# The last w_down block split into two PSUM banks, with its closing chain done in halves

### Which function is being tuned?

```python
D_MODEL, SEQ, D_FF, RMS_EPS = 2048, 512, 5632, 1e-6

def rms_norm(x, g):
    y = x * lax.rsqrt(jnp.mean(x * x, axis=-1, keepdims=True) + RMS_EPS)
    return y * g

def reference(x, ...):
    ...                     # S5 mixer, windowed attention, gated merge
    x = x + merged @ w_o[l]
    h2 = rms_norm(x, norm2_g[l])
    x = x + (jax.nn.silu(h2 @ w_gate[l]) * (h2 @ w_up[l])) @ w_down[l]
    return rms_norm(x, normf_g)
```

### What was edited?

The last block `d1` goes into two PSUM banks of 256 columns. Each unit is streamed first for its left half, then for its right. In the last pair, ScalarE evicts the left half while TensorE streams the right one, and two transposes of the left half stand after the second k tile of the right half. VectorE evicts the right half. Each half is turned, added and squared by itself. The squares are summed one tile of 64 columns at a time into one 64-column region, and the square root reads that PSUM region with the scale and the epsilon as its arguments. The products for the squares of `d0` move from behind `turn d1` to ahead of the last pair of `d1`, and a root on one column stands in ScalarE's list there. The gain of the right eight tiles is applied after both halves are added.

```diff
          "turn b0", "fix1 4-8", "b1:1-2", "y1", "l0:0-1", "turn b1", "l0:1-2"]
 ORDER += ["turn l0"] + chain(["a0", "a1"]) + ["turn a1"] + chain(["o0", "o1"]) + ["turn o1"]
 _ff = chain([f"F{n}" for n in range(FFN)])
-ORDER += [_ff[0], "norm2"] + _ff[1:] + [f"turn F{FFN - 1}"] + chain(["d0", "d1"]) + ["turn d1", "out"]
+ORDER += [_ff[0], "norm2"] + _ff[1:] + [f"turn F{FFN - 1}", "d0:0-11", "d1:0-1", "turn d0", "d1:1-10", "squares", "d1:10-11",
+                                        "ends", "out"]
 
 
 UNITS, INDEX, BLOCK, BEGUN = [], {}, {}, {}
...
         xhi_ready, xlo_ready, xg_ready = sem("xhi_ready"), sem("xlo_ready"), sem("xg_ready")
         sqk_ready, sqk_added, k_done, tile_done = sem("sqk_ready"), sem("sqk_added"), sem("k_done"), sem("tile_done")
         u_out, u_scaled, own_out, zeroed = sem("u_out"), sem("u_scaled"), sem("own_out"), sem("zeroed")
+        half_done, half_seen = sem("half_done"), sem("half_seen")
         sq_ready, ssq_done, var_ready = sem("sq_ready"), sem("ssq_done"), sem("var_ready")
         root_ready, rs_ready, r2_ready, cols_done, col_ready = (sem("root_ready"), sem("rs_ready"), sem("r2_ready"),
                                                                 sem("cols_done"), sem("col_ready"))
...
             return (tmp if of is None else of)[:, 0:n * 4 * HP].rearrange("p (n q w) -> p n q w", q=2, w=2 * HP)
 
         entry = tmp[:, 2 * TOK * MO - 2 * HP * MO:].rearrange("p (m w) -> p m w", w=2 * HP)
+        def quarter(tile, i):
+
+            return tile.rearrange("p (e i) t -> p e i t", e=2)[:, :, 2 * i:2 * i + 2, :]
+
+        def turned_half(i):
+
+            return turn[(BLOCK["d1"] + i) % 2][:, :].rearrange("p (e i t) -> p e i t", e=2, t=TOK)[:, :, 2 * i:2 * i + 2, :]
+
         block = ctx.enter_context(nc.Block())
 
 
...
                 elif step == "y1":
                     act.wait_ge(y_arg, 1)
                     run(g_v[:, :, :], g_v[:, :, :], ACT.Tanh, scale=GELU_C).then_inc(y_tanh, 1)
-                elif step in ("norm2", "out"):
-                    act.wait_ge(var_ready, 2 if step == "norm2" else 3)
+                elif step == "squares":
+                    act.wait_ge(col_ready, 1)
+                    run(col[:, 6:7], col[:, 5:6], ACT.Sqrt)
+                elif step == "out":
+                    act.wait_ge(ssq_done, 3)
+                    run(r2[:, 0, :], side[2][:, 0:TOK], ACT.Sqrt, scale=1.0 / D, bias=col[:, 5:6]).then_inc(root_ready, 1)
+                elif step == "ends":
+                    nb = BLOCK["d1"]
+                    act.wait_ge(half_done, 1)
+                    act.wait_ge(turned, nb - 1)
+                    run(g_sb[nb % 2][:, 0:256], acc[nb % 2][:, 0:256], ACT.Copy, scale=0.5).then_inc(g_ready, 1)
+                    for i in range(2):
+                        act.wait_ge(half_seen, i + 1)
+                        run(quarter(sq[:, 8:16, :], i), quarter(x1[:, 8:16, :], i), ACT.Square).then_inc(sq_ready, 1)
+                elif step == "norm2":
+                    act.wait_ge(var_ready, 2)
                     run(r2[:, 0, :], r2[:, 0, :], ACT.Sqrt).then_inc(root_ready, 1)
                 elif kind == "turn":
                     job, n = rest, int(rest[1:])
...
                     v.scalar_tensor_tensor(zz[:, :, :], g_v[:, :, :], 1.0, y_v[:, :, :], ALU.add, ALU.mult
                                            ).then_inc(zz_ready, 1)
                     dve.wait_ge(zz_ready, 1)
-                elif step in ("norm2", "out"):
-                    last = step == "out"
-                    dve.wait_ge(ssq_done, 3 if last else 2)
+                elif step == "norm2":
+                    dve.wait_ge(ssq_done, 2)
                     mine(v.tensor_reduce(sum_sq[:, :], side[2][:, 0:4 * TOK].rearrange("p (k t) -> p t k", t=TOK), AX.X,
                                          ALU.add))
                     v.tensor_scalar(r2[:, 0, :], sum_sq[:, :], 1.0 / D, EPS, ALU.mult, ALU.add
                                     ).then_inc(var_ready, 1)
-                    dve.wait_ge(root_ready, 3 if last else 2)
+                    dve.wait_ge(root_ready, 2)
                     mine(v.reciprocal(r2[:, 0, :], r2[:, 0, :]))
-                    if last:
-                        for i in range(2):
-                            part = slice(8 * i, 8 * i + 8)
-                            v.tensor_tensor(xo[:, part, :], xo[:, part, :],
-                                            r2[:, 0:1, :].to_broadcast([P, 8, TOK]), ALU.mult).then_inc(out_ready, 1)
-                    else:
-                        v.tensor_copy(r2[:, 1, :], r2[:, 0, :]).then_inc(r2_ready, 1)
-                        dve.wait_ge(cols_done, 1)
-                        v.tensor_copy(col[:, 3:4], side[3][:, 0:1]).then_inc(col_ready, 1)
+                    v.tensor_copy(r2[:, 1, :], r2[:, 0, :]).then_inc(r2_ready, 1)
+                    dve.wait_ge(cols_done, 1)
+                    v.memset(col[:, 5:6], EPS)
+                    v.tensor_copy(col[:, 3:4], side[3][:, 0:1]).then_inc(col_ready, 1)
+                elif step == "ends":
+                    nb = BLOCK["d1"]
+                    for i in range(2):
+                        if i:
+                            dve.wait_ge(units_done, len(UNITS))
+                            v.tensor_scalar(g_sb[nb % 2][:, 256:512], side[0][:, 0:256], 0.5, None, ALU.mult
+                                            ).then_inc(g_ready, 1)
+                        dve.wait_ge(turned, nb + 1 + i)
+                        mine_x = quarter(x1[:, 8:16, :], i)
+                        v.tensor_tensor(mine_x, mine_x, turned_half(i), ALU.add).then_inc(half_seen, 1)
+                    dve.wait_ge(half_seen, 2)
+                    mine(v.tensor_tensor(xo[:, 8:16, :], x1[:, 8:16, :], gain(2, 8, 8), ALU.mult))
+                elif step == "out":
+                    dve.wait_ge(root_ready, 3)
+                    mine(v.reciprocal(r2[:, 0, :], r2[:, 0, :]))
+                    for i in range(2):
+                        part = slice(8 * i, 8 * i + 8)
+                        v.tensor_tensor(xo[:, part, :], xo[:, part, :],
+                                        r2[:, 0:1, :].to_broadcast([P, 8, TOK]), ALU.mult).then_inc(out_ready, 1)
                 elif kind == "turn" and rest[0] not in "qg":
                     job, n = rest, int(rest[1:])
                     seen = turned_block(job)
...
                     elif job[0] == "d":
                         v.tensor_tensor(eight(x1, 8 * n), eight(x1, 8 * n), seen, ALU.add).then_inc(read_dve, 1)
                         dve.wait_ge(*turn_read(BLOCK[job]))
-                        mine(v.tensor_tensor(xo[:, 8 * n:8 * n + 8, :], x1[:, 8 * n:8 * n + 8, :], gain(2, 8 * n, 8), ALU.mult))
+                        mine(v.tensor_tensor(xo[:, 0:8, :], x1[:, 0:8, :], gain(2, 0, 8), ALU.mult))
 
 
         @block.tensor
...
                     for j in range(UK):
                         k = UK * i + j
                         for e, u in enumerate(us):
-                            if us[1] == len(UNITS) - 1 and j:
-                                pe.wait_ge(last_here[e][j - 1], 16)
                             rows = slice(64 * e, 64 * e + 64)
                             ins = mm(acc[nb % 2][rows, :], still[job[0]][:, k, :], k_tiles(ring[PLACE[u]], NB)[:, j, :],
                                      start=k == 0, stop=k == kt - 1)
                     ins.then_inc(units_done, 2)
 
-            def add_squares(job):
-
-                n, last = int(job[1:]), job[0] == "d"
+            def add_squares(n):
+
                 if n == 0:
-                    take(2, var_ready, 3 if last else 2)
-                pe.wait_ge(sq_ready, (2 if last else 0) + n + 1)
+                    take(2, var_ready, 2)
+                pe.wait_ge(sq_ready, n + 1)
                 for h in range(2):
                     k0 = 8 * n + 4 * h
                     ins = mm(side[2][:, 0:4 * TOK], ones[:, :], sq[:, k0:k0 + 4, :].rearrange("p k t -> p (k t)"),
                              start=k0 == 0, stop=k0 == 12)
                 return ins
+
+            def last_squares(tiles):
+
+                for k in tiles:
+                    ins = mm(side[2][:, 0:TOK], ones[:, :], sq[:, k, :], start=k == 0, stop=k == 15)
+                return ins
+
+            def flip_half(i):
+
+                nb = BLOCK["d1"]
+                pe.wait_ge(g_ready, nb + 1 + i)
+                pe.wait_ge(*turn_read(nb - 2 + i))
+                for j in range(2):
+                    ins = flip(turned_half(i)[:, :, j, :], g_sb[nb % 2][:, 256 * i + P * j:256 * i + P * j + P], ident[:, :])
+                ins.then_inc(turned, 1)
+
+            def stream_last(i0, i1):
+
+                nb, n = BLOCK["d1"], DEPTH_OF["d"] // UK
+                if i0 == 0:
+                    take(0, turned, nb + 2)
+                    pe.wait_ge(g_ready, nb - 1)
+                for i in range(i0, i1):
```

(49 more changed lines are left out.)

### Where does the old version spend its time?

How to read it: one execution, slowest core, us unless ns; L and a number is a source line. 1 busy time by engine, 2 the same in 40 slices (tenths; PEclk the granted TensorE clock), 3 DMA queues, 4 the chain that set the end, 5 groups by cost and what they waited for, 6 DMA issues and landing times.

```text
span 735.1 us, 7262 instructions; the slowest of 8 cores (726.8 to 735.1 us)
## 1 busy us (share of the span) xinstructions
PE 584.9 (80%) x2999; PEld 267.7 (36%) x2999; DVE 200.3 (27%) x415; ACT 107.0 (15%) x191; POOL 22.9 (3%) x35
## 2 busy tenths in 40 slices
PE   9999999999969488998986676666676675757575
PEld 7788846635424222332222222222222222212122
DVE  4987411599999511010000000000000000000002
ACT  5554431333130000010100000000000000000001
POOL 0000002042010000000000000000000000000000
PEclk9999999999988678888879999999999999999999
DMA  8999989999999999999999999999999999999981
GB/s 218 292 267 348 332 292 323 338 340 338 341 331 341 335 326 340 344 341 342 331 343 340 346 341 333 340 341 338 342 331 340 340 346 342 323 343 342 341 258 45
DMA packets 45328, 236.62 MB, mean 322 GB/s; under 512 B 6480, under 2 KB 15824, under 8 KB 18544
## 3 DMA queue, kind: packets, MB, share of 16 engines
q1 hardware_dynamic: 44224, 233.85, 95.0%
q10 hardware_dynamic: 864, 1.72, 0.8%
q0 software_dynamic: 208, 0.59, 0.4%
HBM read 235.56 MB, written 0.52 MB: 321 GB/s over the span
## 4 chain that ended last, share of the span: by engine, by line
DMA 50%; PE 33%; DVE 13%; SPq 1%; issue 1%; ACT 1%; DVEq 0%
DMA ring<-w_U 29%; DMA ring<-w_d 19%; PE acc L982 19%; PE side L918 5%; DVE tmp L145 3%; PE turn L918 3%; PE acc L918 3%; DVE own L146 2%; DMA w_raw<-w_u 2%; DVE own L148 2%; PE turn L1141 1%; PE side L1074 1%; DVE power L329 1%; DVE b_tmp L330 1%; PE side L1060 1%
## 5 line engine op out<-in xcount | busy, mean ns | idle before, releaser
L982 PE MATMUL acc<-ring,xg 128*64 128x512 f32 x1024 | 254.4, 644 | 73.7 <-DMA ring<-w_U 73.1
L982 PEld LDWEIGHTS acc<-ring,xg 128*64 128x64 f32 x1024 | 81.8, 146 | 227.6 <-issue 226.4
L982 PE MATMUL acc<-ring,m_t 128*64 128x512 f32 x352 | 88.3, 647 | 42.0 <-DMA ring<-w_d 40.5
L886 DVE SCALAR_TENSOR_TENSOR s_c<-s_b,turn 128x256 f32<-128x256 f32 x11 | 4.6, 421 | 237.4 <-ACT s_b L607 237.4
L982 PEld LDWEIGHTS acc<-ring,m_t 128*64 128x64 f32 x352 | 29.8, 147 | 99.2 <-issue 97.5
L891 DVE TENSOR_TENSOR x<-x,turn 128x512 f32<-128x512 f32 x2 | 1.4, 688 | 129.5 <-PE turn L1141 129.5
L982 PE MATMUL acc<-ring,mrg 128*64 128x512 f32 x128 | 34.1, 700 | 1.5 <-DVE mrg L876 1.5
L530 ACT ACTIVATE g_sb<-acc 128x512 f32<-128x512 f32 x9 | 5.4, 595 | 189.8 <-PE acc L982 189.8
L530 ACT ACTIVATE g_sb<-acc,col 128x512 f32<-128x512 f32 x11 | 7.6, 687 | 172.4 <-PE acc L982 170.9
L658 DVE TENSOR_TENSOR w_low<-w_raw,wk_hi 128x1024 fp32r<-128x1024 f32 x16 | 19.6, 1226 | 18.5 <-ACT wk_hi L481 16.4
L918 PE MATMUL side<-wk_hi,xk_hi 128*128 128x512 f32 x64 | 20.2, 392 | 0.6 <-ACT wk_hi L481 0.5
(11 more groups left out here) (203 smaller groups left out, 526.7 us busy)
## 6 DMA issues: line engine op xcount, KB each, us to landing
ring<-w_G SPq DMA_DIRECT2D x44, 1024.0 KB, 33.6
ring<-w_U SPq DMA_DIRECT2D x44, 1024.0 KB, 34.1
ring<-w_d SPq DMA_DIRECT2D x42, 1024.0 KB, 34.0
ring<-w_g SPq DMA_DIRECT2D x32, 1024.0 KB, 12.2
ring<-w_o SPq DMA_DIRECT2D x16, 1024.0 KB, 24.8
ring<-w_q SPq DMA_DIRECT2D x8, 1024.0 KB, 19.3
ring<-w_b SPq DMA_DIRECT2D x8, 1024.0 KB, 17.9
ring<-w_a SPq DMA_DIRECT2D x8, 1024.0 KB, 19.0
```

The source lines that it names most:

```text
L982: ins = mm(acc[nb % 2][rows, :], still[job[0]][:, k, :], k_tiles(ring[PLACE[u]], NB)[:, j, :], start=k == 0, stop=k == kt - 1)
```

### What were the times without the change?

| | before |
|---|---|
| median of three runs | 743.06 us |
| profiled execution | 736.85 us |
| its span on the slowest core (core 3) | 735.1 us |
| spans of the eight cores | 726.8 to 735.1 us |
| TensorE busy | 584.9 us (80%) |
| VectorE / ScalarE busy | 200.3 / 107.0 us |
| DMA, mean over the span | 322 GB/s |
| DMA in the chain that ended last | 50%, TensorE 33%, VectorE 13% |
| chain on core 3 behind the last product (start us, us) | eviction 725.59, 0.61; turn 726.24, 0.67; add 727.00, 0.70; squares on ScalarE 727.72, 0.64; sum 728.41, 1.15; root 730.33, 0.26; reciprocal 730.62, 0.56; scaling of the first half 731.21, 0.69 |

### What happened to the run time?

New time over old: 1.0036, so close to no change.

Over 20 runs of each on one chip the changed kernel took 743.71 us (median) and the kernel before 740.91 us. The ratio is 1.0036, with a 95% interval of 1.0024 to 1.0047. Three of the 20 runs of the changed kernel and two of the kernel before took over 760 us; the medians have them in, the ratio leaves such slow runs out. The change makes the kernel slower by about a third of a per cent.

The account below looks back on a forecast made before the run. TensorE, not memory, was taken to bound the closing stretch. The stream ending 2.8 us later, less 1.0 us saved behind it, made the kernel about 1.8 us longer; 743.5 us was predicted, range 736 to 752.

Parts of the forecast that it names:

- TensorE, not the memory, is the limit in the last stretch: Last two pairs of d1: 32 records run back to back in 7.10 us, so anything queued there moves the end.
- The eight products cost about 2.3 us: Squares of the first eight tiles, ahead of the last pair: 16 records, each loading 128x128 ones, estimated at 2.3 us.
- The stream ends 2.8 us later: End of the last block's products: 2.3 us for early squares, about 0.3 first-half flip, 0.2 allowed for the last two pairs.
- the two transposes of the left half: Inside the last pair's stream: the first half's flip adds about 0.3 us.
- 256-column products in place of 512-column ones: Last two pairs: same columns streamed, record cost close to half of the present 0.22 us; 0.2 us allowed.
- Behind it the new tail saves 1.0 us: From the stream's end to the end of the reciprocal: about 4.6 us instead of 5.6, without reduction and scaling.
- Each set of four squares: Behind the stream, on TensorE: about 1.2 us for four squares of the first half, 1.3 for the later four.
- 1.8 us more forecast: Whole kernel: stream end 2.8 us later less 1.0 saved behind it, about 1.8 us longer, 0.2%.
- The way to slower, 256-column products at 0.2 us a record: All eleven pairs of the last block: 6.4 us a pair, 70.4 instead of 60.6, no memory waits, about 754 us.

### Why was the prediction right in direction and size, and which terms were off?

Three words for what follows. A pair is two units of weights that TensorE streams together; the last block has eleven. The tail is the time from the end of TensorE's last wait for weights, ahead of the last pair but one, to the start of the final scaling. The kernels ran on three chips: the result on the first, where the change's ratio to the kernel before is 1.0036 (1.0024 to 1.0047), the experiments on a second and a third, each beside the kernel before.

**Main cause, shown.** The kernel got slower because the products that sum the first eight tiles' squares were moved ahead of the last pair. There TensorE works back to back and sets the end, and they cost 1.93 us of it. In the kernel before they ran behind the transposes, while VectorE added and ScalarE squared, and were not on the path. With those products alone moved to an earlier pair, where TensorE waits for weights (second chip), the kernel took 730.43 us, 0.9985 of the kernel before (0.9972 to 0.9998). The whole change (third chip) took 732.22, ratio 1.0027 (1.0016 to 1.0038). With the products made twice in the place where the change has them (second chip) it took 734.96 us, ratio 1.0045 (1.0029 to 1.0062). The tail, on cores that ran it at full granted clock, went 12.55, 14.31, 16.11 us in that order, against 12.88 before.

**"TensorE, not the memory, is the limit in the last stretch": held, with less slack than supposed.** In the kernel before, the 32 records of the last two pairs ran in 7.10 us without a wait. But with the products moved away, the left half of the last pair took 2.05 us instead of 1.88, and the 1.93 us removed gave back 1.76. On another core of that run twelve records of this half took 1.29 us and the next three 1.05 at full clock: the last pieces of weights came late. So on the core compared 0.17 of the 1.93 us would have gone to waiting in any case.

**"The eight products cost about 2.3 us": 1.93. This is the term that was sized wrong.** It was built from 0.13 us for a record that streams one column, plus 0.03 us of streaming for 64. That is 16 x 0.16 = 2.6 us and not 2.3; the 0.13 alone gives 2.1. A record of 64 columns came every 0.12 us (1.93 / 16), and the 16 additional ones of the run with the products made twice every 0.11 (1.78 / 16), no slower than with one column. So the 64 streamed columns added nothing. That the load of the 128 columns of ones sets the pace is my reading; in the timeline of the whole change on the third chip, core 1, the loads fill 1.86 of the 2.00 us of these 16 records. The Trainium skill's page "TensorE: Matmul & The Clock Gate", section "LDWEIGHTS (loading the stationary operand)", puts a load at its number of columns divided by 1.2, in ns, which makes an estimate of 107 ns for 128 columns. The 111 and 121 ns a record measured here are 4 and 13% above it.

**"The stream ends 2.8 us later": 2.66.** The parts are 1.93 for the products, 0.37 for the two transposes of the left half (0.3 was forecast), and about 0.33 for 256-column products in place of 512-column ones (0.2 was forecast): the pieces of the two pairs ran in 7.43 us (1.95, 1.73, 1.88, 0.86, 1.01) instead of 7.10. The chain also starts 0.04 later. The sum came out near because the first term was forecast too high and the other two too low.

**"Behind it the new tail saves 1.0 us": 1.20.** From the end of the products to the final scaling it took 4.45 us instead of 5.65. Each set of four squares was 1.10 to 1.12 us where 1.2 and 1.3 were forecast. The net on core 3, the one compared, was 14.31 - 12.89 = 1.42 us against 1.8 forecast.

**The time: 1.8 us more forecast; 2.8 measured on the first chip (medians 743.71 and 740.91), 1.3 on the third (732.22 and 730.9).** The ratios 1.0036 (1.0024 to 1.0047) and 1.0027 (1.0016 to 1.0038) overlap. That the forecast of 743.5 us lies 0.2 from the 743.71 measured is luck: it does not follow from the working, which gives 744.9 from the median of the three runs known then (743.06 + 1.8), and the median of the kernel before over 20 runs was 2.15 us lower than that of the three.

By the trace the tail accounts for 1.4 us at full granted clock. The profiled execution of the changed kernel on the first chip had 0.81 or less in the last stretch of six cores, and tails of 16.6 to 17.9 us on five of them; the profiled execution of the kernel before had 1.00 there. One die of that execution was at 0.78 to 0.80 long before, between 480 and 660 us, in code that the change doesn't touch. So the change is not shown to bring the lower clock about. Whether it explains the larger difference on that chip stays open. The same page of the Trainium skill, section "Seeing it yourself", tells of a peak-current limit that holds a whole die at 13/16 of the clock when three or more of its cores run dense matmuls. The 0.81 in the last stretch of all four cores of that die agrees with the level. On the other die two cores ended at 0.81 and two at 1.00, and on the third chip all eight cores of the same kernel streamed the same matmuls with clocks of 0.91 to 0.94 between 480 and 660 us and no die at 0.81. There the traces do not agree with it.

**The way to slower, 256-column products at 0.2 us a record: did not come.** 16 records took 1.95 us, 0.12 each, and TensorE still waited for weights ahead of the pairs. With the split undone and the rest kept (second chip), the tail was 15.7 to 16.9 us on six cores instead of 14.31, part of it from a lower granted clock; at full clock it would be 15.1, an estimate, so the split earns 0.8 us there. By the time alone, ratio 1.0037 (1.0022 to 1.0051), that run is not told apart from the whole change. With the split kept and the squares summed behind the stream much as before, the tail was 12.77 us against 12.88, and the time level with the kernel before (ratio 0.9991, 0.9977 to 1.0005).

**What the change spends once more.** Four squares of the left half stand in TensorE's queue ahead of the right half's transposes, which could have started 0.5 us earlier. With the two exchanged, the tail was 13.93 us instead of 14.31 on the cores at full clock; the time did not show it (ratio 1.0028, 1.0013 to 1.0044).

### What carries over to other kernels?

Before moving work "out of the closing chain", look at whether the engine has idle time at the new place. A wait in an early pair of the stream was free (tail 12.55 us); one pair before the end the same products cost nearly all they take (14.31). For products with few streamed columns look at what one instruction costs, not at its columns: summing squares by 64 columns took 1.10 us for four tiles, while 256 columns an instruction took 1.15 for eight. Behind the last squaring the 64-column squares took 1.12 us where 128-column ones took 0.73, and those 0.39 us eat most of what the dropped reduction (0.43) and scaling (0.21) give back.

### What did the runs show of the hardware that was not expected?

- Records with a 128x128 stationary operand cost nearly the same with one streamed column (8 in 1.05 us, 0.13 each), with 64 (16 in 1.93 us, 0.12 each) and with 128 (8 in 1.09 us, 0.14 each). With 256 it was 4 in 1.15 us, 0.29 each.
- TensorE's granted clock can fall in the closing chain. With the block evicted whole and nothing in the gaps, TensorE was idle for 0.70 and 1.51 us, and the 16 records behind ran slower on all eight cores: at 0.50 of the clock, in 3.68 us instead of 1.93, on the slowest by this measure, and at 0.78, in 2.46 us, on the best. Where the last idle time was 0.65 us (the kernel before) the clock stayed at 1.00 on all cores, and where it was 0.96 (the whole change on the third chip) on seven of eight. Squares that seem to fill a gap for nothing may so have a use; no run put them back alone.
- It can also fall at the start of the tail, behind the last wait for weights: after 2.70 us of idle time one pair's left half took 3.47 us instead of 1.95, at 0.57, yet on the same core 2.52 us of idle time were followed by 1.00. Three cores of the run with the products made twice and two of the run with the transposes exchanged show it, the slowest core of each among them. A single core's tail, and a single execution's time, so say less than several cores' tails.
- TensorE work added to the queue near the end was additive: 1.78 us more records, 1.80 us more tail. Taking 1.93 us away gave back 1.76.
